# Late vectors loaded in pair 3, parameters and halves of x ahead of weight halves, turns three ahead, more dummies

**Profiler page.** How to read it: one execution, slowest core, us unless ns; L and a number is a source line. 1 busy time by engine, 2 the same in 40 slices (tenths; PEclk the granted TensorE clock), 3 DMA queues, 4 the chain that set the end, 5 groups by cost and what they waited for, 6 DMA issues and landing times. The chain is left out here.

```text
span 1472.5 us, 31039 instructions
## 1 busy us (share of the span) xinstructions
PE 1449.1 (98%) x11035; PEld 1426.7 (97%) x11035; DVE 880.7 (60%) x1488; ACT 627.1 (43%) x890; POOL 191.3 (13%) x340
## 2 busy tenths in 40 slices
PE   8999999999999999999999999999999999999996
PEld 8899999999999999999999999999999999999996
DVE  7686656555443437677676767676767544545444
ACT  6343334333333334454545454535353443333442
POOL 4000000002000000413131313131312000000000
PEclk9999999999999999999999999999999999999998
DMA  8464554556655558596969697969796655555543
GB/s 271 160 168 140 158 163 150 176 161 197 211 183 169 186 169 230 165 290 181 294 177 297 174 293 179 301 172 295 179 288 170 216 185 169 184 174 187 173 160 140
DMA packets 311366, 292.13 MB, mean 198 GB/s; under 512 B 82913, under 2 KB 297657, under 8 KB 310657
## 3 DMA queue, kind: packets, MB, share of 16 engines
q1 hardware_dynamic: 292032, 242.79, 56.6%
q0 software_dynamic: 18960, 48.48, 9.6%
q10 hardware_dynamic: 336, 0.37, 0.1%
HBM read 266.12 MB, written 25.44 MB: 198 GB/s over the span
## 5 line engine op out<-in xcount | busy, mean ns | idle before, releaser
L1089 DVE TENSOR_TENSOR wlo<-raw,whi 128x1024 fp32r<-128x1024 f32 x416 | 506.8, 1222 | 514.9 <-ACT whi L823 512.6
L823 ACT ACTIVATE whi<-raw 128x1024 fp32r<-128x1024 f32 x416 | 439.4, 1058 | 680.4 <-PE ps L458 648.7
L456 PE MATMUL ps<-xh,whi 128*128 128x288 f32 x2304 | 684.0, 297 | 2.8 <-DVE xl L1224 2.8
L457 PE MATMUL ps<-xl,whi 128*128 128x288 f32 x2304 | 682.6, 296 | 0.0
L458 PE MATMUL ps<-xh,wlo 128*128 128x288 f32 x2304 | 679.8, 295 | 0.0
L456 PEld LDWEIGHTS ps<-xh,whi 128*128 128x128 f32 x2304 | 434.2, 188 | 7.8 <-DVE xl L1224 3.1
L457 PEld LDWEIGHTS ps<-xl,whi 128*128 128x128 f32 x2304 | 433.8, 188 | 0.4
L458 PEld LDWEIGHTS ps<-xh,wlo 128*128 128x128 f32 x2304 | 433.5, 188 | 0.0
L456 PE MATMUL ps<-yh,whi 128*128 128x288 f32 x768 | 228.5, 298 | 0.0
L457 PE MATMUL ps<-yl,whi 128*128 128x288 f32 x768 | 228.1, 297 | 0.0
L458 PE MATMUL ps<-yh,wlo 128*128 128x288 f32 x768 | 227.3, 296 | 0.0
(11 more groups left out here) (358 smaller groups left out, 1027.2 us busy)
## 6 DMA issues: line engine op xcount, KB each, us to landing
raw<-in_w_in_dram SPq DMA_DIRECT2D x320, 512.0 KB, 3.7
raw<-in_w_pb_dram SPq DMA_DIRECT2D x32, 512.0 KB, 3.2
Cin<-in_state_mlstm_C_dram POOLq DMA_DIRECT2D x16, 1024.0 KB, 8.4
Xb<-in_state_mlstm_C_dram SPq DMA_DIRECT2D x256, 64.0 KB, 3.7
out_dram<-Cin POOLq DMA_DIRECT2D x16, 1024.0 KB, 6.0
raw<-in_w_pa_dram SPq DMA_DIRECT2D x32, 512.0 KB, 3.2
raw<-in_w_out_dram SPq DMA_DIRECT2D x32, 512.0 KB, 3.2
bcs<-rows_d POOLq DMA_DIRECT2D x8, 304.0 KB, 3.7
```

The costliest lines, as they stand in the source:

```text
L456: nc.tensor.matmul(out, whi[:, c, kk, cols], mh_[:, k, :], start=(k == 0), stop=False)
L457: nc.tensor.matmul(out, whi[:, c, kk, cols], ml_[:, k, :], start=False, stop=False)
L823: nc.scalar.activation(whi[:, c], raw[:, c], ACT.Copy).then_inc(hi_ready, 1)
L1089: nc.vector.tensor_tensor(wlo[:, c], raw[:, c], whi[:, c].bitcast(F32), ALU.subtract).then_inc(lo_ready, 1)
```

**Starting point.**

| what | value |
| --- | --- |
| median of 3 runs | 1472.92 us (1472.65 to 1475.27) |
| the profiled execution's own time | 1474.01 us |
| its span | 1472.5 us |
| TensorE products busy | 1449.1 us (98%) |
| VectorE busy | 880.7 us (60%) |
| ScalarE busy | 627.1 us (43%) |
| GpSimd busy | 191.3 us (13%) |
| DMA over the span | 292.13 MB, mean 198 GB/s |

**Task.**

```python
h = _rmsnorm(x, g_pre)
proj = jnp.einsum('btd,dn->btn', h, w_in)
q_pre, k_pre, v_a, o_pre, za, ig_pre, fg_pre, u, vb, zb, ga, gb = _split_columns(proj)
...
vb_n = _layernorm(vb, ln_g, ln_b)
y_b = _spatial_gating(u, vb_n, w_s, b_s) * jax.nn.silu(zb)
merged = (jax.nn.sigmoid(ga) * jnp.einsum('btc,cd->btd', y_a, w_pa)
          + jax.nn.sigmoid(gb) * jnp.einsum('btc,cd->btd', y_b, w_pb))
out = jnp.einsum('btd,de->bte', merged, w_out)
y = x + _rmsnorm(out, g_post)
```

**Modification.** The vectors `bsb`, `lng` and `lnb` (0.5, 1 and 1 MB as they land) are loaded behind the gates' rows instead of in pair 0's stretch. The four loads of `prow` go from ScalarE's queue to GpSimd's. The parameters and the variance of x are made ahead of the first weight subtraction for pair 2, and TensorE turns the parameters one chunk earlier. In pairs 4 to 7 the high and low halves of x go ahead of the weight halves, and in the first gMLP pair the statistics of the layer norm go ahead of one subtraction. x is turned three tiles ahead of its use, from the third tile on, instead of four; the splits of pair 0's weights stand one tile earlier. TensorE runs 16 dummy products instead of 3 ahead of the first turn.

```diff
@@ TensorE
         pe.transpose(ps[:, 6, 0:KT], g_rows16[:], ident[0:KT, 0:KT]).then_inc(par_t, 1)
-        idle_run(3)
+        idle_run(16)
...
         def turn_w_s():
-            pe.wait_ge(w_sp_in, 32)
+            pe.wait_ge(w_sp_in, 16)
...
         def x_piece(k):
 
-            if k + CK < KT:
-                turn_x(k + CK)
+            if k == 2:
+                turn_x(CK)
+            if 2 <= k < KT - 3:
+                turn_x(k + 3)
             pe.wait_ge(x_lo, k + 1)
...
                     if first and (s, c) == (0, 3):
                         gate_sums()
+                        turn_par()
                     if first and (s, c) == (1, 0):
-                        turn_par()
                         turn_w_s()
@@ ScalarE
-        act.dma_start(prow[:, 0, :], w_conv.rearrange("j (n p) -> (j n) p", p=P)).then_inc(par_in, 16)
...
-            if k % CK == 1 and k > CK:
-                split_hi(0, k // CK, first=True)
+            if k in (3, 8, 12):
+                split_hi(0, (k + 1) // CK, first=True)
...
                 for c in range(CHUNKS):
-                    split_hi(pair + 1, c)
-                    if first and s == 0 and c < 3:
-                        square_x(c)
                     if not (first or second):
                         k = 8 * i - 16 + 4 * s + c
                         act.wait_ge(x_ev, KT + k + 1)
                         nc.scalar.activation(xh[:, ds(k, 1), :], xT[:, ds(k, 1), :], ACT.Copy).then_inc(x_hi, 1)
+                    split_hi(pair + 1, c)
+                    if first and s == 0 and c < 3:
+                        square_x(c)
@@ VectorE
-            if k % CK == 1 and k > CK:
-                split_lo(0, k // CK)
+            if k in (3, 8, 12):
+                split_lo(0, (k + 1) // CK)
...
                     if scale:
                         scaled_x(k)
+                        lower_x(k)
                     split_lo(V0 + 1 + s + 2 * i, c)
-                    if scale:
-                        lower_x(k)
...
-        v_body(0, {(0, 1, 0): (), (0, 3): (gates_a,), (1, 0): (parameters, w_s_masked, x_variance),
-                   (1, 2): (w_s_blocks, x_diagonals)})
+        v_body(0, {(0, 1, 0): (), (0, 3): (gates_a, parameters, x_variance), (1, 0): (w_s_masked, x_diagonals),
+                   (1, 2): (w_s_blocks,)})
...
             if first:
-                split_lo(G0 + 1, 0)
                 from_turned(1, 7, 7 * PW)
                 layer_norm_stats()
+                split_lo(G0 + 1, 0)
...
-                dve.wait_ge(ln_in, 32)
+                dve.wait_ge(ln_in, 48)
@@ GpSimd
             pool.dma_start(m0[:], state_m.rearrange("b h -> h b")).then_inc(gb_in, 16)
+        pool.dma_start(prow[:, 0, :], w_conv.rearrange("j (n p) -> (j n) p", p=P)).then_inc(par_in, 16)
...
         pool.dma_start(wsn[:], w_s.rearrange("g t s -> t g s")).then_inc(w_sp_in, 16)
-        pool.dma_start(bsb[:].rearrange("p g t -> p (g t)"), b_s.rearrange("g t -> (g t)").partition_broadcast(P)
-                       ).then_inc(w_sp_in, 16)
-        pool.dma_start(lng[:], ln_g.partition_broadcast(P)).then_inc(ln_in, 16)
-        pool.dma_start(lnb[:], ln_b.partition_broadcast(P)).then_inc(ln_in, 16)
...
             pool.dma_start(m_s.rearrange("b h -> h b"), gmn[:, 1:]).then_inc(m_out, 16)
+        pool.dma_start(bsb[:].rearrange("p g t -> p (g t)"), b_s.rearrange("g t -> (g t)").partition_broadcast(P)
+                       ).then_inc(ln_in, 16)
+        pool.dma_start(lng[:], ln_g.partition_broadcast(P)).then_inc(ln_in, 16)
+        pool.dma_start(lnb[:], ln_b.partition_broadcast(P)).then_inc(ln_in, 16)
```

More of the change, by code:

```diff
@@ L830, in _ @@
         act.dma_start(xt[0:S, 2, :], xs_v).then_inc(x_smp_in, 16)
-        act.dma_start(prow[:, 0, :], w_conv.rearrange("j (n p) -> (j n) p", p=P)).then_inc(par_in, 16)
-        act.dma_start(prow[0:32, 1, :], b_conv.rearrange("(n p) -> n p", p=P)).then_inc(par_in, 16)
-        act.dma_start(prow[32:48, 1, :], g_pre.rearrange("(n p) -> n p", p=P)).then_inc(par_in, 16)
-        act.dma_start(prow[48:64, 1, :], g_head.rearrange("h (n p) -> (h n) p", p=P)).then_inc(par_in, 16)
         act.wait_ge(const_v, 1)
@@ L1725, in _ @@
             pool.dma_start(m0[:], state_m.rearrange("b h -> h b")).then_inc(gb_in, 16)
+        pool.dma_start(prow[:, 0, :], w_conv.rearrange("j (n p) -> (j n) p", p=P)).then_inc(par_in, 16)
+        pool.dma_start(prow[0:32, 1, :], b_conv.rearrange("(n p) -> n p", p=P)).then_inc(par_in, 16)
+        pool.dma_start(prow[32:48, 1, :], g_pre.rearrange("(n p) -> n p", p=P)).then_inc(par_in, 16)
+        pool.dma_start(prow[48:64, 1, :], g_head.rearrange("h (n p) -> (h n) p", p=P)).then_inc(par_in, 16)
         pool.dma_start(nrow[:], state_n.rearrange("b h d -> (b h) d")).then_inc(gb_in, 16)
```

**After the run.** Change in run time: +0.32%.

The changed kernel takes 1478.49 us (median of 8 executions, 1477.4 to 1480.35) against 1474.03 us for the kernel before, timed beside it: a ratio of 1.0032, with a 95% interval of 1.0022 to 1.0042. It is slower by 4.5 us. The profiled execution has a span of 1477.5 us, 5.0 us more than before.

The account below looks back on a forecast made before the run. The prediction took TensorE, busy for 98% of the span, as the bound. Its terms, 6.1 + 4.4 + 1.0 - 0.3 = 11.2 us saved, gave 1461.7 us, from 1459.3 to 1466.0 eight times in ten.

Parts of the forecast that it names:

- the start: At the start TensorE waits 2.1 us for x, then works at half clock; more dummies gain about 1.0 us.
- the stop for `xl`: Where the last lower half of x follows the last weight split: 2.8 us vanishes, plus 1.6 us of low clock.
- The stop at 40 us: Before 43.50 us TensorE waits for `par_set`: the 3.48 us stop and 2.7 us of low clock go, together 6.1 us.
- The vectors in pair 3: Way to a slower end (chance 0.03): late vectors starve pair 3's weights, a stop of 7 us and its low clock.
- The turns three ahead: Turning x three tiles ahead may cost 0.3 us at a split.
- A microsecond saved there should move the end by a microsecond: At three TensorE stops in the first 150 us: TensorE hardly waits behind them, so savings reach the end in full.

**Why the prediction was wrong.**

Forecast was 1461.7 us, 11.2 us less than before, and measured was 1478.49 us. The main cause is the one part that was counted as a gain of 4.4 us: the high and low halves of x made ahead of the weight halves in pairs 4 to 7. That order alone, put on the kernel before, made it 11.3 us slower (1484.14 us). With this order and the place of the vectors undone, the other parts gave 7.0 us (1466.6 us), near the 6.8 us that the sum has for them (6.1 + 1.0 - 0.3). Part of that agreement is luck: the start lost time instead of winning 1.0 us, and the low clock behind the stop for `xl`, 1.7 us in the kernel before, happened not to follow in that kernel. With the new order on top of those parts the kernel took 1477.81 us, 5.0 us more than before: a turn of 12.0 us.

- **The stop at 40 us, 6.1 us: right.** TensorE waited there for the parameters, which VectorE made behind a weight subtraction. In the changed kernel the stop is gone and the clock in the stretch is 1.00. TensorE runs 0.5 us late at the first product of the gates (28.46 us against 27.92 us) and 5.8 us early at the product with `r_diag`, at the end of pair 1 (47.56 us against 53.35 us), so 6.3 us were won between them. (The two parts given for it, 3.48 and 2.7 us, add up to 6.2 us.) The prediction held that the parameters' new place or the vectors' would do alone. For the parameters this is shown: with the vectors put back ScalarE still waited 5.5 us for weights there, and TensorE did not stop. The vectors' new place alone was not tried.

- **The stop for `xl`, 2.8 us and 1.6 us of low clock: the step that failed.** The prediction said: "With x ahead it vanishes." It followed the last tile only, where the old order put the low half of x behind the last weight split (1.06 us on ScalarE, 1.23 us on VectorE), and did not follow the fifteen tiles before it. There the old order had hidden something: while VectorE subtracted weights, ScalarE copied the high half of x, and the low half found it ready (VectorE shows no wait for it between 80 and 140 us). In the new order VectorE scales a tile, waits 0.73 us for ScalarE's high half, then waits 0.39 us for the high weight half, which ScalarE now makes only behind the high half of x. Each engine works in the order written, so the next tile starts when this one has ended on both: the two engines form one chain. A tile takes 3.17 us, a pair with its unpacking 15.07 us, and TensorE needs 13.24 us. In the changed kernel TensorE's turns of finished pairs came 15.07 and 15.05 us apart. TensorE was stopped for 3.4 and 1.6 us at such turns, by ScalarE's copy of the result (`vf`) that came late, and for 6.8 us by `xl`, the largest of the stops. The low clock behind it stayed too (0.66 from 140 to 150 us). When VectorE scaled x one tile earlier, with everything else left as changed (but for a loop written out), a tile without waits took 1.88 us, VectorE's 16 waits for the high half fell from 11.6 to 1.0 us, the stop for `xl` was gone, and the kernel took 1465.31 us, 7.5 us less than before.

- **The vectors in pair 3: named as the danger, and mis-sized.** The prediction's way to a slower end was the late vectors, with a stop of 7 us, and its sum has no term for them. Moving them back alone changed nothing clear of the scatter (1477.81 us). But they are not free: with the old order of halves put back, late vectors gave 1472.1 us and early ones 1466.6 us, against 1472.82 and 1473.62 us for the kernel before in the same runs. With the vectors late ScalarE waits 6.5 us for weights, and TensorE stops for 2.1 us. With that order they took away 6.3 of the 7.0 us. In the changed kernel they don't show, probably because the slower chain covers them. With x scaled one tile ahead the late weights still stopped TensorE for 2.2 us, and the low clock behind that cost 1.8 us: by estimate 4.0 us, about what that kernel (7.5 us less than before) lacks of the 11.2 us forecast, though the two need not be the same. Early vectors with that fix were not run.

- **The start, 1.0 us: wrong, and small.** The clock rose as expected (1.00 from 5 to 11.4 us, before 0.74). But the 16 dummies keep TensorE until 9.6 us, and x had come by 7.9 us in the kernel before; the first product starts at 11.68 us, 0.2 us later than before, with one tile of x fewer turned by then. At the first product of the gates the lag is 0.5 us. The estimate put the overrun at half a microsecond and it is some 1.8 us, as a dummy takes 0.29 us (the 16 run from 4.92 to 9.61 us).

- **The turns three ahead, 0.3 us: no cost.** Between 10 and 30 us the changed kernel shows no wait of TensorE but the 0.6 us in front of that first product.

- **"A microsecond saved there should move the end by a microsecond": right, in both directions.** The lag at the first product of pair 8 was 5.3 us and at the end 5.0 us. With the order and the vectors both undone that product came 5.9 us earlier than before (131.50 us) and the end 6.3 us earlier.

The Trainium skill says, on the page "PSUM — Partial Sum Buffer", section "Engine vs sequencer instructions", that the queues of ScalarE, VectorE and GpSimdE are strict FIFO (first in, first out). This trace agrees: ScalarE's copy of a pair's result stood behind the chain's weight split, and TensorE waited for such copies for 3.4 us (split at 96.82 us, copy at 97.77 us) and 1.6 us (split at 126.95 us, copy at 127.89 us).

**What to carry to other kernels.**

When two engines hand pieces to each other, count the hand-overs in each order before moving one ahead: an order that looks worse for the last piece may be the one that keeps the two engines at work at once. Compare the time of the loop's longest chain across engines, hand-over waits included, with the pace of the engine that bounds the kernel; busy shares don't show it (VectorE was busy 33.6 of 50 us between 92 and 142 us, and still set the pace). Putting the producer's next step one piece ahead removes the waits without giving up the order, and a cost that a longer chain covers, as the late loads seem to be here, shows only once that chain is gone.

**What the runs showed of the hardware.**

- The same stop, 2.84 us for `xl`, was followed by different clocks. The stretch from 130 to 142 us, which holds the end of the stop and all of the low clock, had 0.86 in the kernel before, 0.72 in the changed kernel with the old order of halves put back, and 1.00 with the vectors moved back too. A low clock behind a stop of this length can't be counted on from one trace.

- The store of 0.2 KB (the 64 values of `m_s`) lands 8.0 us after its issue in the kernel before and 10.0 us in the changed one, where the vectors are loaded right behind it. With the vectors moved back to their early place it still took 9.1 us, and 10.9 us with the old order of halves put back as well. So the vectors add at most a part, and the store is slow in every one of these kernels. VectorE waits for it, 1.1 us before and 3.1 us in the changed kernel. This wait is not the loss: with both put back it was 4.0 us, in a kernel 7.0 us faster than before.
